# Opening loads, recast opening weights, a two-pass last projection, and tanh in place of sigmoid

## The chip, the cores and the metric

The kernel runs on all eight cores of one Trainium2 chip, one program for all of them. Each core has TensorE (matmuls, PE in the rows; its weight loads are PEld), VectorE (DVE), ScalarE (ACT), GpSimd (POOL) and SyncE (SP), which here only issues DMAs. The metric is device microseconds of the slowest core, as the median of several runs. Eight cores share four sequences: core c and core c + 4 each do one half of sequence c and no data passes between them.

## The reference

Two layers of a hybrid decoder, each of the form below, on x of 4 × 2048 tokens × 2048 channels:

```
h = rms_norm(x, pre_w)
za, zb, zc, zd, gate = split(h @ w_in)
ya = rwkv7(token_shift(za))        # delta-rule recurrence, 8 heads of 64
yb = window_attention(zb)          # window 128, sinks, ALiBi
yc = pooling(zc)                   # windows 2, 4, 8, 16
yd = spatial_gating(zd)            # 128 x 128 lower-triangular mixing
x = x + rms_norm((concat(ya, yb, yc, yd) * silu(gate)) @ w_out, post_w)
```

In the recurrent branch the part that the change touches is, per channel:

```
decay = exp(-exp(-0.5) * sigmoid(w0 + tanh(wd) @ w_up))    # as the kernel writes it; C0 = -exp(-0.5)
a = sigmoid(a0 + ad @ a_up)
kk = normalise(k * k_k);  k = k * (1 + (a - 1) * k_a);  b = kk * a
```

## The kernel before

Each core works through eight **units** of 512 tokens (four tiles of 128): four F units of layer 0, then S and R units of layer 1 in between and behind, in the order F0 F1 F2 S0 F3 S1 R2 R3. S units do only the part that the recurrence and the next blocks need. The last unit, number 7, is R3.

All engines walk one list, `STAGES`. It is made window by window: window w, of 72 slots, holds the recurrence of unit w (the "lane" steps z0, sv, post, for eight groups g, nine slots each), the second half of unit w − 1 (its last output projection, `O0` to `O7`, and the norm `o1`, `o2`, `o3` with the residual), and the first half of unit w + 1 (`ldn` load, `n1` square, `n2` scaling, `n3` transposes into `hT`, then projections and the preparation of the recurrence, `lo`, `lora`, `pa`, `pb`, `pc`). Window −1 is the opening, window 8 the end.

The big projections are cut into **groups** of 256 or 128 columns (`X0`, `A0a`, ..., `Q0`, `GA0`, `O7`). Each is one weight block of 1 MB (or half) in one of three buffers `wbuf`, and feeds one or two chunks `c` of 16 to 32 matmuls (lines 687 to 694). `dense` gives every group a window of slots, and `deal` spreads the chunks evenly between the lane steps. A chunk takes one of three rotating PSUM banks.

Weights come in fp32. The first time a layer needs a group, GpSimd's queue loads it with a cast to bf16 (`pool_cast`, line 1518) and SyncE's queue stores the bf16 block to `wsc` in HBM (line 1646); later units load that (`sp_load`, line 1591). `FIRST` holds the first use of each group. The buffer of group j may be filled again when group j − 3's matmuls are done and its store has landed.

SyncE and GpSimd run their queues in order: a DMA that waits holds everything behind it. GpSimd also raises variances to the power −0.5 for all norms (lines 1544, 1550, 1555), in the same order.

In the opening SyncE issues x0, the norm weight `pw`, the bf16 constants `cb`, x1 to x3, the small constants (signal `d_cst`), and the staged small weights (`d_stg`, lines 1624 to 1636). ScalarE, VectorE and TensorE wait for all of `d_cst` before anything else (`act_prog`, `dve_set`, `pe_prog`).

At the end, window 8, each group `O0` to `O7` is used for both its chunks, c = 0 (tiles 0 and 1) and c = 1 (tiles 2 and 3), before the next group; `o1` waits for the second chunk of `O7`. The residual is read back by gathers from `xs` (line 1575, GpSimd's queue) into `xres`, two buffers for four tiles.

The lora step (line 1051, 1053) evaluates a sigmoid, the steps after it exponentials (lines 1060 to 1070). The attention uses exponentials too (lines 1108, 1122), the gates SiLU (line 1029), the gating branch GELU (lines 1021, 1024), and the `lo` step a tanh (line 1045). ScalarE loads a table when the function it needs is not in the one it holds.

Of the kernel before, what the change touches and what calls it, by code (L numbers as in the profile page):

```python
# [47 lines left out]

def before(u, par=False, layer=False):
# [37 lines left out]
GNAMES = list(GCOLS)  # L87

# [10 lines left out]
def window(w):  # L99
# [40 lines left out]
    if light:  # L140
# [3 lines left out]
    for i, (a, b, c, d) in enumerate(post):  # L144
        put(a, w - 1, "ldo", i)
# [4 lines left out]
    if w < 0:  # L150
        pre = ((33, 34, 35, 36), (33, 34, 36, 37), (33, 34, 37, 38), (33, 34, 38, 39))
# [38 lines left out]
def dense(w):  # L190
# [30 lines left out]
def deal(w, s, small):  # L221
# [3 lines left out]
    for u, g, cnt, lo, hi in dense(w):  # L225
        for c in range(cnt):
# [9 lines left out]
    for t in range(NT):  # L236
# [6 lines left out]
        while todo:  # L243
            x = min((x for x in todo if x[0] <= t), key=lambda x: (x[3:5] != last, x[1]), default=None)
# [3 lines left out]
            last = x[3:5]  # L248
# [23 lines left out]
J = {ug: j for j, ug in enumerate(JL)}  # L272
FIRST = {}
for _j, (_u, _g) in enumerate(JL):
    FIRST.setdefault((lay(_u), _g), _j)
FIRSTC, LASTC, LASTIN = {}, {}, {}
for st in STAGES:
    if st[0] == "ch":
        FIRSTC.setdefault((st[1], st[2]), st[3])
        LASTC[st[1], st[2]] = st[3]  # L280
        if st[2][0] != "O":
# [50 lines left out]
OMU, OKA, NKK, MUF = 0, 13, 17, 21  # L332
NDC = 34
# [97 lines left out]
def build():  # L431
# [161 lines left out]
    d_cb, d_cst, d_stg = sig("dma_bf16_const", 16), sig("dma_const", 16), sig("dma_stage", 16)  # L593
# [5 lines left out]
    d_gx = [sig("dma_gather%d" % i, 16) for i in range(2)]  # L599
    d_o = [sig("dma_out%d" % i, 16) for i in range(2)]  # L600
# [49 lines left out]
    def first(u):  # L650
        return u == 0


    def pe_chunk(q, u, g, c, part, of):
# [4 lines left out]
        if part == 0:  # L659
            q.wait_ge(d_cast[j % NW], j)  # L660
            q.wait_ge(d_w[j % NW], j)
            if g[0] == "O":
# [19 lines left out]
        elif g[0] in "OCV":  # L682
            src = yT if g[0] == "O" else h
# [356 lines left out]
    def act_prep(q, kind, u, p=0, half=0):  # L1040
# [7 lines left out]
        if kind == "lora":  # L1048
            q.wait_ge(p_pr, u, p, "w")
            q.wait_ge(v_pr, pp[0], pp[1], "B")  # L1050
            e.activation(out=tw[:, :], in_=bank("LW", u, p)[:, :], func=AF.Sigmoid, bias=pc(u, W0 + p)).then_inc(*a_pr.hit(u, p, "sgw"))
            q.wait_ge(p_pr, u, p, "a")
            e.activation(out=tav[:, :], in_=bank("LA", u, p)[:, :], func=AF.Sigmoid, bias=pc(u, A0 + p)).then_inc(*a_pr.hit(u, p, "av"))
        elif kind == "pa" and half == 0:
# [74 lines left out]
    def act_norm(q, kind, u, i):  # L1129
        e = q.e  # L1130
        if kind in ("n1", "o1"):
# [7 lines left out]
            else:  # L1139
                q.wait_ge(a_ch, u, "O7", 1)  # L1140
# [635 lines left out]
```

## Time and profile before

| | |
|---|---|
| median of 3 runs | 2697.67 us (2683.66 to 2698.79) |
| profiled execution | 2710.09 us |
| its span, slowest core | 2708.6 us |
| spans of the eight cores | 2669.9 to 2708.6 us |
| TensorE busy | 2198.2 us, 81% |
| VectorE, ScalarE, GpSimd busy | 56%, 45%, 7% |
| moved by DMA | 393.12 MB, mean 145 GB/s |

Busy is the time in which an engine computes; waiting and issuing don't count. A share over the span is a mean over stages with different limits, so the stages are read from timelines and windows. The span runs from the first to the last instruction on the slowest core.

### The profile page before, as it was taken

To read this page: it belongs to the slowest core of one execution; us is meant where nothing else is said; L and a number is where in the kernel's file an instruction comes from. 1 tells how busy PE (TensorE), PEld (TensorE's weight loads), DVE (VectorE), ACT (ScalarE), POOL (GpSimd) and SP (SyncE) were. 2 spreads that over 40 slices of the span, in tenths; PEclk is the share of its full clock that TensorE was granted. 3 is DMA by queue.
4 is the path that set the end of the run, shared out by engine and by line. 5 is a ranking of instruction groups with operands and counts; after the bars stand their busy time and mean duration, and the time that the engine had idled before them with its cause. 6 is when DMAs were issued, how large, how long until landed. Compare 5 with 4: busy or idle time off the path is not lost.

```text
span 2708.6 us, 52093 instructions; the slowest of 8 cores (2669.9 to 2708.6 us)
## 1 busy us (share of the span) xinstructions
PE 2198.2 (81%) x18588; PEld 1399.9 (52%) x18588; DVE 1506.6 (56%) x3648; ACT 1221.4 (45%) x2094; POOL 177.1 (7%) x241
## 2 busy tenths in 40 slices
PE   1797888988879987789778977887788778998885
PEld 1354444755445764347544643475456444676454
DVE  1464565555565565655566566555655565566522
ACT  2343544326643456534444464454443544435622
POOL 1010000000000011000000000000001000010000
PEclk9897889998889999987788988998899789999997
DMA  8799336885223574556532332257349324894144
GB/s 211 148 173 201 111 81 150 196 256 178 71 87 106 172 242 102 133 114 189 165 116 78 140 94 94 94 164 240 113 111 209 112 76 123 180 266 153 63 141 155
DMA packets 60714, 393.12 MB, mean 145 GB/s; under 512 B 7088, under 2 KB 9392, under 8 KB 16048
## 3 DMA queue, kind: packets, MB, share of 16 engines
q1 hardware_dynamic: 48368, 305.91, 33.9%
q0 software_dynamic: 12096, 83.89, 17.9%
q8 instruction: 156, 2.56, 0.4%
q14 instruction: 94, 0.77, 0.1%
HBM read 364.61 MB, written 92.27 MB: 169 GB/s over the span
## 4 chain that ended last, share of the span: by engine, by line
PE 48%; DMA 15%; DVE 14%; ACT 11%; issue 10%; DVEq 1%; SPq 1%; ACTq 0%; POOL 0%; POOLq 0%
PE ps L694 23%; PE ps L687 12%; DMA wsc<-s_wbuf 4%; PE ps L796 2%; PE ps L800 2%; DMA s_wbuf<-w_in_p 2%; DMA s_xt<-x 2%; PE ps L790 2%; DMA s_xt<-xs,s_idx 1%; DVE s_mx L1406 1%; ACT s_Pt L1108 1%; DMA s_yT<-x 1%; DMA s_distF<-role_dist 1%; DMA s_wbuf<-w_out_p 1%; ACT L1029 1%
## 5 line engine op out<-in xcount | busy, mean ns | idle before, releaser
L694 PE MATMUL ps<-s_hT,s_wbuf 128*128 128x512 bf16 x4032 | 1031.1, 402 | 50.6 <-DVE s_carry L1221 11.5
L694 PEld LDWEIGHTS ps<-s_hT,s_wbuf 128*128 128x128 bf16 x4032 | 386.1, 102 | 477.3 <-issue 158.6
L687 PE MATMUL ps<-s_wbuf,s_yT 128*128 128x256 bf16 x3072 | 376.9, 281 | 10.6 <-DVE s_yT L1230 4.6
L1094 ACT CAST s_LTt<-ps 128x512 bf16<-128x512 f32 x384 | 225.0, 586 | 279.5 <-PE ps L796 277.4
L687 PEld LDWEIGHTS ps<-s_wbuf,s_yT 128*128 128x128 bf16 x3072 | 301.6, 101 | 53.8 <-issue 13.4
L1349 DVE TENSOR_TENSOR s_Zt<-ps,s_Zt 128x256 bf16<-128x256 f32 x448 | 187.7, 419 | 146.3 <-PE ps L790 132.4
L1352 DVE CAST s_Lt<-ps 128x512 bf16<-128x512 f32 x320 | 218.7, 683 | 4.3 <-PE ps L800 3.8
L790 PE MATMUL ps<-s_Zt,s_LTt 128*128 128x64 bf16 x1536 | 114.7, 200 | 115.1 <-DVE s_Zt L1349 56.7
L687 PE MATMUL ps<-s_wbuf,s_hT 128*128 128x256 bf16 x1536 | 188.5, 279 | 0.3 <-DVE s_ot L1422 0.3
L790 PEld LDWEIGHTS ps<-s_Zt,s_LTt 128*128 128x128 bf16 x1536 | 82.7, 101 | 178.0 <-issue 158.6
L687 PEld LDWEIGHTS ps<-s_wbuf,s_hT 128*128 128x128 bf16 x1536 | 149.7, 100 | 22.7 <-issue 2.4
L796 PE MATMUL ps<-s_LTt,s_Lt 128*128 128x128 bf16 x1280 | 134.0, 232 | 7.4 <-DVE s_Lt L1352 5.2
L1108 ACT ACTIVATE s_Pt<-ps,s_nm 128x256 bf16<-128x256 f32 (+1 forms) x192 | 88.5, 466 | 102.6 <-DVE s_nm L1408 102.1
L1038 ACT COPY s_o<-ps 128x512 f32<-128x512 f32 x96 | 56.3, 586 | 152.9 <-PE ps L687 152.9
L1550 POOL TENSOR_TENSOR s_grs<-s_gve,s_nhalf 128x4 f32<-128x4 f32 x48 | 64.7, 1347 | 923.2 <-DVE s_gve L1379 923.2
L1318 DVE SCALAR_TENSOR_TENSOR s_LR<-ps,s_beta,s_cb 128x256 bf16<-128x256 f32 (+1 forms) x256 | 97.4, 443 | 48.1 <-PE ps L740 47.6
L1406 DVE TENSOR_REDUCE s_mx<-ps 128x2 f32<-128x512 f32 (+1 forms) x96 | 64.7, 674 | 98.4 <-PE ps L856 76.4
L1431 DVE TENSOR_SCALAR s_nsm<-s_nsm 128x1 f32<-128x1 f32 x56 | 8.5, 152 | 192.5 <-ACT s_hT L1150 191.7
L800 PE MATMUL ps<-s_Lt,s_LTt 128*128 128x128 bf16 x1024 | 108.2, 233 | 0.0
L904 PE MATMUL ps<-s_cb,s_xt 128*128 128x128 bf16 x480 | 40.7, 251 | 82.1 <-DVE s_xt L1437 69.8
L1239 DVE TENSOR_TENSOR s_yT<-s_yT,s_sgt 128x512 bf16<-128x512 bf16 x72 | 30.7, 427 | 119.3 <-ACT s_sgt L1029 119.2
L1029 ACT ACTIVATE s_sgt<-ps 128x512 bf16<-128x512 f32 x96 | 57.4, 598 | 86.4 <-PE ps L694 85.9
(226 smaller groups left out, 3407.9 us busy)
## 6 DMA issues: line engine op xcount, KB each, us to landing
s_wbuf<-wsc SPq DMA_DIRECT2D x133, 1024.0 KB, 5.8
wsc<-s_wbuf SPq DMA_DIRECT2D x60, 1024.0 KB, 10.1
s_wbuf<-w_in_p POOLq DMA_DIRECT2D x44, 1024.0 KB, 11.1
s_xt<-x SPq DMA_DIRECT2D x22, 1024.0 KB, 8.5
s_wbuf<-w_out_p POOLq DMA_DIRECT2D x16, 1024.0 KB, 12.6
s_wbuf<-wsc SPq DMA_DIRECT2D x24, 512.0 KB, 4.7
s_pw<-pre_norm_w SPq DMA_DIRECT2D x8, 1024.0 KB, 10.8
xs<-s_xt SPq DMA_DIRECT2D x8, 1024.0 KB, 7.2
```

What stands on the lines that cost most here:

```text
L687: mm = e.matmul(P[:, ii * 256:(ii + 1) * 256], lhsT=src[:, k, i * 128:(i + 1) * 128], rhs=wt[:, k, :], start=(k == 0), stop=(k == 15))
L694: mm = e.matmul(P[:, :], lhsT=wt[:, k, c * 128:(c + 1) * 128], rhs=h[:, k, :], start=(k == 0), stop=(k == 15))
L790: mm = e.matmul(S2[:, hh * 64:(hh + 1) * 64], lhsT=lt[hh], rhs=Zt[k % 2][:, hh * 64:(hh + 1) * 64], start=True, stop=True)
L796: mm = e.matmul(S1[:, hh * 128:(hh + 1) * 128], lhsT=ll[hh], rhs=lt[hh], start=True, stop=True)
L800: mm = e.matmul(S0[:, hh * 128:(hh + 1) * 128], lhsT=lt[hh], rhs=ll[hh], start=True, stop=True)
L1029: e.activation(out=sgt[n % 2][:, :], in_=P[:, :], func=AF.Silu).then_inc(*a_ch.hit(u, g, c))
L1094: e.copy(out=LTt[k % 2][:, :, :].rearrange("p h t -> p (h t)"), in_=S1[:, :]).then_inc(*a_ln.hit(G, "LT", k))
L1108: ins = e.activation(out=Pt[e_][:, cc, c0:256], in_=P[:, cc * 256 + c0:(cc + 1) * 256], func=AF.Exp, bias=nm[i % 2][:, h:h + 1], accum_out ...
L1318: ins = e.scalar_tensor_tensor(out=LR[b][:, e_, pi, 0:nt], in0=P[:, pi * 256:pi * 256 + nt], scalar=beta[:, pr[pi], ch, e_:e_ + 1], in1=m2 ...
L1349: e.tensor_tensor(out=Zt[(k + 1) % 2][:, :], in0=S2[:, 0:256], in1=Zt[k % 2][:, :], op=ALU.add).then_inc(*v_ln.hit(G, "Z", k))
L1352: e.tensor_copy(out=Lt[k % 2][:, :, :].rearrange("p h t -> p (h t)"), in_=S0[:, :]).then_inc(*v_ln.hit(G, "L", k))
L1406: e.tensor_reduce(out=mx[:, h:h + 3:2], in_=Pv, axis=AX.X, op=ALU.max).then_inc(*v_at.hit(u, i, g, e_, "mx"))
```

## The change

The change has five parts.

1. **Opening loads.** x0 is followed at once by the small constants, then `pw`, `cb`, x1 to x3 and the lora weights; the casts of the first three groups leave GpSimd's queue only after its power for tile 1; the staged weights of pooling and gating wait for the first cast. The square, scaling and transposes of the tiles are interleaved.
2. **Opening weights unstored.** `X0`, `A0a`, `A0b`, `A1a`, `A1b` of layer 0 are cast for unit 0 without a store, and cast again and stored for unit 1.
3. **Opening order.** `X1` of unit 0 moves from window −1 to slots 0 to 25 of window 0; the lora steps of pairs 0 and 1 come earlier.
4. **Last projection in two passes.** For the last unit, c = 0 of `O0` to `O7`, then c = 1 of `O5`, `O6`, `O7` (still in the buffers) and of `P0` to `P4`, which are `O0` to `O4` loaded again. The gathers of the residual move to slots 36 to 39 of window 7, with two more buffers in `hT`; the stores go to GpSimd's queue.
5. **Sigmoid by tanh.** sigmoid(z) = (1 + tanh(z/2))/2, with the halves folded into constants (`HKK`, `OKA`, `C0`) and the ones into VectorE's products.

The diff, cut to its core:

```diff
+for _i in range(5):
+    GCOLS["P%d" % _i] = GCOLS["O%d" % _i]
...
     for p, u, t in ((2, w, 2), (3, w, 11), (0, w + 1, 48), (1, w + 1, 56)):
-        put(t + 2 * (p == 0), u, "lora", p)
-        for i, at in enumerate((3, 4)):
+        put(t + (1 if w < 0 and p == 0 else 2 * (p == 0)), u, "lora", p)
+        for i, at in enumerate((3, 4) if w >= 0 else (0, 0) if p else (1, 1)):
             put(t + at, u, "pa", p, i)
...
+    if w == NU:
+        post = ((None, 14, 15, 16), (None, 16, 17, 18), (None, 27, 28, 29), (None, 28, 29, 30))
...
+        if w == NU - 1:
+            put(36 + i, w, "ldo", i)
...
+        d += [(w - 1, "O%d" % i, (0,), 6, 12) for i in range(8)]
+        d += [(w - 1, g, (1,), 13, 25) for g in ("O5", "O6", "O7", "P0", "P1", "P2", "P3", "P4")]
+    d += [(w, "X1", 2, 0, 25)] * first(w)
...
+FIRST_ONLY = ("X0", "A0a", "A0b", "A1a", "A1b")
...
+KEPT = dict(FIRST)
+for _g in FIRST_ONLY:
+    KEPT[0, _g] = J[1, _g]
...
-            e.activation(out=tw[:, :], in_=bank("LW", u, p)[:, :], func=AF.Sigmoid, bias=pc(u, W0 + p)).then_inc(*a_pr.hit(u, p, "sgw"))
+            e.activation(out=tw[:, :], in_=bank("LW", u, p)[:, :], func=AF.Tanh, scale=0.5, bias=pc(u, W0 + p)).then_inc(*a_pr.hit(u, p, "sgw"))
...
-                q.wait_ge(a_ch, u, "O7", 1)
+                q.wait_ge(a_ch, u, *(("O7", 1) if u < NU - 1 else ("O7", 0) if i < 2 else ("P4", 1)))
...
-            e.tensor_tensor(out=tw[:, :], in0=te[:, :], in1=tw[:, :], op=ALU.subtract).then_inc(*v_pr.hit(u, p, "pw"))
+            e.scalar_tensor_tensor(out=tw[:, :], in0=te[:, :], scalar=-1.0, in1=tw[:, :], op0=ALU.add, op1=ALU.subtract).then_inc(*v_pr.hit(u, p, "pw"))
...
-        if FIRST[l, g] != j:
+        if not FIRST[l, weights(g)] <= j <= KEPT[l, weights(g)]:
             return
...
-        for j in range(NW):
-            pool_cast(q, j)
...
+                if st == ("n1", 0, 1):
+                    for j in range(NW):
+                        pool_cast(q, j)
...
+            elif kind == "o3" and a[0] == NU - 1:
+                store_tile(q, *a)
...
+    def sp_stage(q):
+
+        e = q.e
+        q.wait_ge(d_cast[0], 0)
...
-                if c == FIRSTC[u, g] and FIRST[l, g] == j:
+                if j == 0 and c == FIRSTC[u, g]:
+                    sp_stage(q)
+                if c == FIRSTC[u, g] and KEPT[l, weights(g)] == j:
                     W = GCOLS[g][1]
```

How the change moves instructions is seen at three places. The first is SyncE's queue at the start of the program, before:

```order
L1624 DMA s_xt<-x 128x2048
L1626 DMA s_pw<-pre_norm_w 128x2048
L1627 DMA s_cb<-cbf 128x2946
L1624 DMA s_xt<-x 128x2048
L1624 DMA s_o<-x 128x2048 x2
L1629 DMA s_pcol<-pcol 128x98
L1629 DMA s_sk<-attn_sinks 128x16
L1629 DMA s_flag<-role_flag 128x1
L1629 DMA s_idx<-role_rows 128x4
L1629 DMA s_distF<-role_dist 128x256
```

and after:

```order
L1669 DMA s_xt<-x 128x2048
L1672 DMA s_pcol<-pcol 128x98
L1672 DMA s_sk<-attn_sinks 128x16
L1672 DMA s_flag<-role_flag 128x1
L1672 DMA s_idx<-role_rows 128x4
L1672 DMA s_distF<-role_dist 128x256
L1674 DMA s_pw<-pre_norm_w 128x2048
L1675 DMA s_cb<-cbf 128x2946
L1669 DMA s_xt<-x 128x2048
L1669 DMA s_o<-x 128x2048 x2
```

The constants stand ahead of x1 to x3 (`s_xt` is x0 and x1, `s_o` x2 and x3). The second place is TensorE's opening, from the transposes of the tiles to the first lane step, before:

```order
L904 MATMUL ps<-s_cb,s_o 128x128 x32
L694 MATMUL ps<-s_hT,s_wbuf 128x512 x48
L691 MATMUL ps<-s_wbuf,s_hT 128x128 x64
L694 MATMUL ps<-s_hT,s_wbuf 128x512 x48
L706 MATMUL ps<-s_lora_t,s_wl 128x512
L708 MATMUL ps<-s_lora_t,s_wl 128x512
L694 MATMUL ps<-s_hT,s_wbuf 128x512 x12
L713 MATMUL ps<-s_cb,s_sq 128x2 x4
L720 MATMUL ps<-s_rkp,s_cb 128x512
```

and after:

```order
L931 MATMUL ps<-s_cb,s_o 128x128 x32
L721 MATMUL ps<-s_hT,s_wbuf 128x512 x32
L733 MATMUL ps<-s_lora_t,s_wl 128x512
L735 MATMUL ps<-s_lora_t,s_wl 128x512
L721 MATMUL ps<-s_hT,s_wbuf 128x512 x48
L733 MATMUL ps<-s_lora_t,s_wl 128x512
L735 MATMUL ps<-s_lora_t,s_wl 128x512
L721 MATMUL ps<-s_hT,s_wbuf 128x512 x36
L740 MATMUL ps<-s_cb,s_sq 128x2 x4
L747 MATMUL ps<-s_rkp,s_cb 128x512
```

The matmuls of `X1` (16 of the first 48 and the 64) are gone from here, and the lora matmuls of pair 0 stand before the `A0` groups, those of pair 1 before `A1`. The third place is ScalarE's end of the program, before:

```order
L1029 ACTIVATE s_sgt<-ps 128x512 x4
L1038 COPY s_o<-ps 128x2x256 x16
L1150 ACTIVATE s_hT,s_nsm<-s_o 128x16x128 x4
L1698 UNCONDITIONAL_BRANCH
```

and after:

```order
L1056 ACTIVATE s_sgt<-ps 128x512 x4
L1065 COPY s_o<-ps 128x2x256 x9
L1177 ACTIVATE s_hT,s_nsm<-s_o 128x16x128
L1065 COPY s_o<-ps 128x2x256
L1177 ACTIVATE s_hT,s_nsm<-s_o 128x16x128
L1065 COPY s_o<-ps 128x2x256 x6
L1177 ACTIVATE s_hT,s_nsm<-s_o 128x16x128 x2
L1760 UNCONDITIONAL_BRANCH
```

The squares of tiles 0 and 1 now lie between the copies of the second pass.

## Rows read from the trace of the kernel before

**Rows 1.** The page's head and busy time of each engine (share, instructions).

```profile
span 2708.6 us, 52093 instructions; the slowest of 8 cores (2669.9 to 2708.6 us)
...
PE 2198.2 (81%) x18588; PEld 1399.9 (52%) x18588; DVE 1506.6 (56%) x3648; ACT 1221.4 (45%) x2094; POOL 177.1 (7%) x241
```

**Rows 2.** Waits, first 70 us: who, released by whom: total us, times, longest.

```profile
ACT L1150 <- DMA s_distF<-role_dist: 44.5, 1, 44.5
```

**Rows 3.** Timeline of the opening: start, us, engine, line, instruction [idle before].

```profile
45.83 1.91 ACT L1150 ACTIVATE s_hT<-s_xt 128x2048 bf16<-128x2048 f32 x1
...
58.32 4.61 DVE L1437 SCALAR_TENSOR_TENSOR s_o<-s_o,s_nsm,s_pw 128x2048 bf16<-128x2048 f32 x2
...
66.30 10.52 PE L694 MATMUL ps<-s_hT,s_wbuf 128*128 128x512 bf16 x48 [1.31 <-ACT s_hT L1156]
76.66 3.74 PE L691 MATMUL ps<-s_wbuf,s_hT 128*128 128x128 bf16 x64
```

**Rows 4.** Tile view, loads of x2 and x3: issue times, then us to landing.

```profile
L1624 SPq DMA_DIRECT2D s_o<-x x2: 495/496/497, 3.3 to 3.9; - x2
...
DMA to landing us min/median/max: 35.4/36.7/38.0
```

**Rows 5.** Windows: stretch, length, busy of five engines, PEclk, DMA share, GB/s.

```profile
30.00:60.00 30.00, 3.32 (x31) 3.11 (x32) 7.57 (x15) 11.19 (x12) 4.30 (x4) 1.00 0.91 269
...
128.00:250.00 122.00, 111.46 (x968) 71.06 (x966) 70.97 (x192) 50.47 (x93) 10.34 (x15) 0.93 0.90 178
...
1860.00:1890.00 30.00, 22.21 (x196) 14.02 (x193) 20.82 (x32) 15.49 (x22) 1.65 (x3) 0.89 0.92 316
```

**Rows 6.** Line 772, first matmul of each lane step, units 0 and 4.

```profile
L772 PE MATMUL ps<-s_Hb,s_AR x18: 216/220/295, 127.9 to 451.7; 128*128 128x128 bf16 x18
...
L772 PE MATMUL ps<-s_Hb,s_AR x18: 216/219/294, 1436.5 to 1736.8; 128*128 128x128 bf16 x18
```

**Rows 7.** Tile view, casts issued in unit 0 up to 243 us, and their landing.

```profile
L1518 POOL DMA_DIRECT2D s_wbuf<-w_in_p x12: 527/530/579, 139.4 to 241.4; - x12
...
DMA to landing us min/median/max: 9.6/15.0/17.7
```

**Rows 8.** The page's DMA issues: count, KB each, median us to landing.

```profile
s_wbuf<-wsc SPq DMA_DIRECT2D x133, 1024.0 KB, 5.8
wsc<-s_wbuf SPq DMA_DIRECT2D x60, 1024.0 KB, 10.1
```

**Rows 9.** Groups on ScalarE, table loads: count | busy us, mean ns | idle before.

```profile
L1051 ACT ACT_TABLE_LOAD x31 | 39.8, 1283 | 34.6 <-PE ps L708 19.8 <-PE ps L706 14.1 <-DVE s_beta L1295 0.4
...
L1060 ACT ACT_TABLE_LOAD x24 | 30.8, 1283 | 37.5 <-DVE s_t_cs L1254 37.5
```

**Rows 10.** Timeline of ScalarE around the lo and lora steps of the last unit.

```profile
2192.12 0.47 ACT L1108 ACTIVATE s_Pt<-ps,s_nm 128x256 bf16<-128x256 f32 x1
...
2193.03 0.64 ACT L1045 ACTIVATE s_lora_t<-s_t_r 64x512 bf16<-64x512 f32 x1
...
2195.66 1.28 ACT L1051 ACT_TABLE_LOAD   x1
2196.96 0.69 ACT L1051 ACTIVATE s_t_w<-ps,s_pcol 128x512 f32<-128x512 f32 x1
```

**Rows 11.** Line 1051: who waited for it, us and times.

```profile
  PE ps L694: 5.2, 5
```

**Rows 12.** Timeline of TensorE, the last output projection.

```profile
2618.67 56.05 PE L687 MATMUL ps<-s_wbuf,s_yT 128*128 128x256 bf16 x512 [1.86 <-DVE s_yT L1230]
```

**Rows 13.** Chain of waits at the end: start us, us, what.

```profile
2690.09 7.10 DMA s_xt<-xs,s_idx
...
2702.01 2.29 DVE s_xt L1448
```

**Rows 14.** Tile view, loads of stored weights from 2612 us to the end.

```profile
L1591 SPq DMA_DIRECT2D s_wbuf<-wsc x6: 319/319/320, 2616.9 to 2653.8; - x6
...
DMA to landing us min/median/max: 4.7/5.2/7.5
```

More of the change, by code:

```diff
@@ L46, in beside_light, with first @@
     return u >= 0 and u + 1 < NU and not full(u + 1)
+def first(u):
+    return u == 0
 def before(u, par=False, layer=False):
@@ L87, with weights @@
 GNAMES = list(GCOLS)
+for _i in range(5):
+    GCOLS["P%d" % _i] = GCOLS["O%d" % _i]
+def weights(g):
+    return "O" + g[1] if g[0] == "P" else g
 FULL_ONLY = ("gn1", "gn2", "yt", "ldo", "o1", "o2", "o3", "S", "T", "V", "OT", "kp", "bd", "pm", "dn", "sg", "zp")
@@ L225, in deal @@
     for u, g, cnt, lo, hi in dense(w):
-        for c in range(cnt):
+        for c in range(cnt) if isinstance(cnt, int) else cnt:
             n = parts(u, g, c)
@@ L247, in deal @@
             todo.remove(x)
-            last = x[3:5]
+            last = x[3:5 + (w == NU)]
             got += x[2]
@@ L562, in xres @@
     def xres(u, i):
+        if u == NU - 1 and i >= 2:
+            return hT[(u + 1) % 2][:, 8 * (i % 2):8 * (i % 2) + 8, :].rearrange("p k t -> p (k t)").bitcast(F32)
         return yT[:, 8 * (i % 2):8 * (i % 2) + 8, :].rearrange("p k t -> p (k t)").bitcast(F32) if beside_light(u) else xt[i % 2][:, :]
@@ L599, in build @@
     d_gx = [sig("dma_gather%d" % i, 16) for i in range(2)]
+    d_end = sig("dma_last_out", 16)
+    d_gl = [sig("dma_last_x%d" % i, 16) for i in range(2)]
     d_o = [sig("dma_out%d" % i, 16) for i in range(2)]
@@ L1459, in dve_prog @@
                 dve_prep(q, kind, *a)
+                q.wait_ge(d_wl, "all")
+                e.tensor_copy(out=wl[:], in_=stg[0][:]).then_inc(*v_set.hit("wl"))
+            elif st == ("akrk", 0, 0):
+                dve_lane(q, kind, *a)
                 dve_stage(q)
@@ L1583, in sp_load @@
         l = lay(u)
-        if FIRST[l, g] == j:
+        f = KEPT[l, weights(g)]
+        if j <= f:
             return
@@ L1637, in sp_prog, with store_tile @@
         d_stg.mark("all")
+    def store_tile(q, u, i):
+        q.wait_ge(v_nm, u, i, "o3")
+        b = UNITS[u][1]
+        q.e.dma_start(out=rows(out_d, b - 2, i) if lay(u) else rows(xs_d[b % 2], b // 2, i), in_=xres(u, i)).then_inc(*(d_end if u == NU - 1 else d_o[i % 2]).hit(u, i))
+    def sp_prog(q):
+        e = q.e
+        sp_first(q)
         for st in STAGES:
@@ L1670, in sp_prog @@
                     e.dma_start(out=dst, in_=src).then_inc(*d_x[i % 2].hit(u, i, kind[2]))
-            elif kind == "o3":
-                u, i = a
-                q.wait_ge(v_nm, u, i, "o3")
-                b = UNITS[u][1]
-                e.dma_start(out=rows(out_d, b - 2, i) if lay(u) else rows(xs_d[b % 2], b // 2, i), in_=xres(u, i)).then_inc(*d_o[i % 2].hit(u, i))
+            elif kind == "o3" and a[0] < NU - 1:
+                store_tile(q, *a)
             elif kind == "z0" and a[1] == 0 and full(a[0]):
```

99 lines of the change are left out of this document (57 added, 42 removed).

## The prediction

> **What bounds the kernel now.** The span is 2708.6 us, and the run around it took 2710.1 us [rows 1]. That run is 12.4 us above the median of the shown runs, 2697.7. The sum below is made against 2710.1 and then subtracted from the median.
>
> I read first who waits in the opening, because the change touches the start, then the unit after it, then the end. ScalarE waits 44.5 us for a transfer of constants before it does anything [rows 2]. The timeline shows what follows: first square of the norm at 45.8, the last two scalings by the norm from 58.3 to 62.9, first projection matmul at 66.3 [rows 3]. So TensorE stands for 66 us, and what ends this is not the arithmetic but the queue: the last two tiles of x were issued at 3.3 and 3.9 us and took 35 to 38 us to land [rows 4], behind and beside three weight casts. In the windows the DMA engines are near full in the opening, and again at 0.90 from 128 to 250 us [rows 5].
>
> The first lane step of unit 0 is at 127.9 us and that of unit 1 at 451.7, so unit 0 takes 323.8 us; unit 4, which has the same work but reads weights already stored as bf16, takes 300.2 [rows 6]. Unit 0 loses some 24 us to its casts: twelve were issued in 102 us, one per 9.3 us, and each took 15.0 us to land [rows 7]; a stored group lands in 5.8 [rows 8].
>
> **The change part by part.**
>
> *First matmul: −30 us.* On SyncE's queue stand now x0, five small constants, the norm weight, the bf16 constants, then x1 to x3, and no cast is issued until GpSimd has done its power for tile 1. That is 5.7 MB of plain transfers. At 269 GB/s (30 to 60 us) they take 21 us; the best stretch of the trace, 316 GB/s, would give 18 [rows 5]. The three casts, issued at about 20 us, share the queue with the end of this, so I put x3 at 27 us. From it to the first matmul: square 1.9, statistics and power about 1.2, scaling 2.3 [rows 3], and 3.4 us from the end of the last scaling (62.9) to the matmul (66.3): 8.8, so 36 us. The weights of X0 are then due; a cast takes 15 us, issued at 20, so they land at 35: as late as the tiles, not later. Bounds: 32 and 42 us, gains of 34 and 24.
>
> *From there to the first lane step: −11.* It was 127.9 − 66.3 = 61.6 us. X1 leaves this stretch: 16 of the 48 matmuls of the first row and the 64 of the next, 3.5 + 3.5 = 7 us [rows 3]. The lora step of pair 0 moves ahead of the A0 groups, so its sigmoid and exponentials run under their 10.5 us of matmuls. Two table loads, 2.6 us, go too. But the order of ScalarE and VectorE now puts the exponentials of pair 1 ahead of the shift of its projections, and TensorE waits there for its three rotating banks, so I count only 1.5 us of the overlap. Bounds 7 (X1 alone) and 20 (the loads and all 10.5 of the overlap on top of it).
>
> *Unit 0 takes X1 in: +13.* It adds 7 us of matmuls and one cast pitch, 9.3 us, to the stretch where DMA is the pace; they run side by side, so the larger counts. The stores of A2a, A2b and X1, three of which lay before 127.9, now start behind SyncE's wait for the staged small weights, at the first lane step: 2.5 MB, 8 us at 316 GB/s, half of it beside idle DMA. Bounds 7 and 25 (all in series).
>
> *Recasting X0, A0a, A0b, A1a, A1b for unit 1: +4.* Five loads of 5.8 us become casts of 15, and their stores are added. They come late in unit 0, where DMA has room, and there are three buffers, so the transfers are covered by the groups ahead of them; what I charge is GpSimd, where a cast that waits for its buffer has the powers of the group norm queued behind it, for which VectorE and then TensorE wait. Bounds 0 and 15 (3 us for each). Without that cover it is the last rival below.
>
> *Sigmoid by tanh: −10.* Counted along ScalarE's program, 52 of its 175 table loads go: all 31 at the sigmoid, 17 of 24 at the first exponential [rows 9] and ten at the attention's, while five at SiLU and one or so elsewhere only change their predecessor and stay. That tanh shares the table of the exponentials is visible: it runs at 2193.0 after them without a load, and the sigmoid at 2195.7 needs one [rows 10]. That frees 67 us of an engine that is busy 45% of the span [rows 1], so most is slack. On TensorE, waits that ended with a sigmoid amount to 5.2 us on the projections [rows 11] and about as much elsewhere; I take 10. Bounds 0 and 25. On VectorE two plain products per pair become products with a constant in them, over the same elements, on an engine busy 56% [rows 1]: nothing.
>
> The page "ScalarE: Activation LUTs", section "What ACT_TABLE_LOAD costs", of the Trainium skill puts a switch at 2.66 us, a load of 1.283 and a drain of 1.38. The load agrees; of the drain this trace shows nothing, since the sigmoid starts 0.02 us after its load ends [rows 10]. By the page's figure the freed time and with it this term would double, to −20.
>
> *The end: −12.* The last projection runs 56.05 us without a pause [rows 12]; from its end at 2674.7 to the end of the span are 33.9 us, for copy, squares, four tiles of norm and residual, two gathers, of which one costs 7.1 on the chain, and the last store [rows 13]. Now two of the four tiles are done under the second pass, and the gathers lie in unit 7. What is left behind the last matmul: copy 0.7, square 1.95, statistics and power 1.0, then on VectorE two scalings and two additions, 9.7 with the gaps, and a store of about 5: 18.4. That saves 15.5. In return a 1 MB group serves 3.5 us of matmul, not 7: ten loads while the passes run, 300 GB/s. Here they took 4.7 to 7.5 us each, alone [rows 14]; with three buffers each has 7.0. At 316 GB/s a group takes 3.3 us, at 269 it takes 3.9, so ten loads lag by 0 to 4 us, and two stores of 1 MB fall into the second pass. I charge 3.5. Bounds −15.5 and 0 (loads at 5 us each).
>
> Sum: −30 − 11 + 13 + 4 − 10 − 12 = −46. 2710.1 − 46 = 2664 for the profiled run; 2697.7 − 46 = **2652 us** as median.
>
> **The rivals.**
> - Unit 0 gives the opening back: casts from X1 on pace it whatever the start, so the first two terms (41) less the +17 already charged, 24, go as well: 2676. For it: DMA at 0.90 there. Against: the casts begin 40 us earlier, and 4.5 MB of stores are gone before it.
> - The two passes wait for their loads: the last term is 0, 2664. For it: 300 GB/s is wanted where 316 is the best stretch. Against: two loads in flight were never tried in this stage.
> - Tanh frees only slack (the change doesn't do what it says): 2662.
> - Each removed switch frees ScalarE for as long again as its load, since the engine empties around it: the same share of twice the time, −20 for that term, 2642. Against: no gap is seen behind a load [rows 10]. This is the rule of the page named above.
> - Slower: recasts exposed in full. A cast of 15.0 and a store of 10.1 [rows 8] in place of 5.8 is 19.3 us, five times 97 instead of 4: 2745. It decides from half of it on: 50 of the 97 use up the sum. Against: in the stretch where all groups were cast so far, unit 0 lost only 24 us over a dozen of them.
>
> **How the numbers follow.** Chances: the forecast 0.60, with its own range 2632 to 2672; opening given back 0.13; passes waiting 0.10; tanh idle 0.07; drain 0.06; slower 0.04. The quoted range, 2622 to 2682, takes in the first four rivals and the terms' bounds as far as they can add up by chance; the fifth is left out. A measurement of this kernel tells about 1% from no change, 27 us. Faster than 2671: nearly all of the forecast (0.55), most of passes and idle tanh (0.13), the drain (0.06) and a part of the first rival (0.04), together 0.78. Slower than 2725: 0.04. The rest, 0.18, is the same.
>
> **What would show it.** First projection matmul at 36 us, and the wait of 44.5 near 10. First lane step at about 87, that of unit 1 near 423 (451.7 − 41 + 17, less what tanh gives). About 123 table loads and none at the line of the first lora tanh except after SiLU. A last stretch of two tiles, 18 us, and waits of TensorE for stored weights under 4 us in the passes. I am wrong if unit 0 takes over 350 us, if the wait for `s_wbuf` in the two passes is over 10 us, or if the distance from the first matmul to the first lane step stays at 60.

## The result, and the profile after

The changed kernel takes 2612.8 us (median of 4 runs, 2609.5 to 2614.7) against 2694.4 for the kernel before: a ratio of 0.970, 95% interval 0.967 to 0.973. That is 82 us less, 3.0%. The forecast was 2652 us with a range from 2622 to 2682: the direction was right, the size about half of what came, and the time lies 9 us below the range.

The page of the changed kernel, its head and busy times (before: [rows 1]):

```profile
span 2609.9 us, 51858 instructions; the slowest of 8 cores (2596.6 to 2609.9 us)
...
PE 2131.6 (82%) x18382; PEld 1382.1 (53%) x18588; DVE 1505.6 (58%) x3654; ACT 1146.4 (44%) x2033; POOL 181.4 (7%) x250
```

ScalarE has 61 instructions and 75 us less. Its timeline and TensorE's in the opening (before: [rows 2, 3]):

```profile
8.66 1.28 ACT L1177 ACT_TABLE_LOAD   x1 [8.66 <-DMA s_distF<-role_dist]
...
37.50 9.40 PE L721 MATMUL ps<-s_hT,s_wbuf 128*128 128x512 bf16 x31 [1.74 <-ACT s_hT L1183]
```

The wait for constants is 8.7 us, not 44.5. The first projection matmul is at 37.5, not at 66.3, and what it waits for is ScalarE's copy of the last transposes, not its weights. The loads of x2 and x3, issued at 5.4 and 6.0 us, landed after 17.4 and 20.7 us (before: [rows 4]); x3 is there at 26.7 us:

```profile
L1669 SPq DMA_DIRECT2D s_o<-x x2: 586/608/630, 5.4 to 6.0; - x2
...
DMA to landing us min/median/max: 17.4/19.1/20.7
```

The first lane steps of units 0 and 1 (before: [rows 6]), with the kernel's line 799 for 772:

```profile
L799 PE MATMUL ps<-s_Hb,s_AR x18: 216/220/295, 89.8 to 409.3; 128*128 128x128 bf16 x18
```

So far this is near the forecast: 87 us for the first lane step, which comes at 89.8. Unit 1 was forecast to start at 423 or somewhat earlier, and starts at 409.

At the end of the program, the last projection and the last loads of stored weights (before: [rows 12, 14]):

```profile
2524.87 49.07 PE L714 MATMUL ps<-s_wbuf,s_yT 128*128 128x256 bf16 x448 [1.85 <-DVE s_yT L1260]
2577.83 8.81 PE L714 MATMUL ps<-s_wbuf,s_yT 128*128 128x256 bf16 x64 [3.90 <-DMA s_wbuf<-wsc]
```

```profile
L1628 SPq DMA_DIRECT2D s_wbuf<-wsc x2: 319/320/320, 2567.0 to 2570.5; - x2
...
DMA to landing us min/median/max: 10.5/10.8/11.0
```

The last two loads took 10.8 us to land, about twice as long as the median before (5.2). TensorE waits 3.9 us for one of them, and the 64 matmuls behind that wait take 8.81 us where 448 before it took 49.07, 7.0 for 64. The windows show why, in TensorE's matmuls (in brackets) and the granted clock:

```profile
2530.00:2570.00 40.00, 40.00 (x369) 35.85 (x367) 7.76 (x6) 10.26 (x15) 1.77 (x3) 1.00 0.65 223
...
2578.00:2582.00 4.00, 4.00 (x24) 2.93 (x23) 0.00 (x0) 0.00 (x0) 0.00 (x0) 0.59 0.88 367
2582.00:2586.00 4.00, 4.00 (x38) 3.54 (x37) 0.00 (x0) 0.59 (x1) 0.00 (x0) 0.98 0.01 2
```

After 49 us of unbroken matmuls at the full 2.4 GHz comes the wait, and the first 4 us behind it run at a granted clock of 0.59, mostly the lower level of 1.2 GHz: 6 matmuls per us, not 9.2. Then the clock is back. So this wait cost more than it lasted. From the last matmul (2586.6) to the end (2609.9) are 23.3 us, not 18.4.

To compare stages, the start of each was read from the timelines of all eight cores of each profiled execution (first projection matmul, first lane step of each unit, last matmul, last instruction). The table has means over the cores, in us; the experiments in it are told below.

| stage | before | changed | tanh undone | tanh alone | X1 back | stored |
|---|---|---|---|---|---|---|
| to the first projection matmul | 65.7 | 36.9 | 36.3 | 66.5 | 36.3 | 36.2 |
| from it to the first lane step | 61.6 | 52.1 | 54.3 | 60.7 | 58.9 | 53.9 |
| unit 0 | 320.4 | 320.4 | 327.2 | 313.3 | 312.7 | 321.0 |
| units 1 to 6 | 1827.1 | 1788.1 | 1817.4 | 1789.4 | 1787.7 | 1784.0 |
| unit 7 and the last projection | 379.2 | 383.9 | 384.5 | 380.1 | 384.0 | 385.4 |
| behind the last matmul | 34.4 | 23.3 | 23.0 | 34.2 | 23.3 | 22.8 |
| span | 2688.5 | 2604.6 | 2642.7 | 2644.1 | 2602.9 | 2603.4 |

The opening gave 38 us (forecast 41), two of them by the tanh. What the forecast does not have are the 39 us of units 1 to 6, in which only the tanh changes anything once unit 1 has recast its five groups. One part of that has nothing to do with the change: in the profiled execution of before, four cores (0, 1, 4, 5) ran most of unit 3 at a granted clock of 0.81; the records of these cores hold that value itself, not a mix of two levels, for 153 to 157 us. The windows of cores 5 and 6 over the same 96 us show it in the column behind POOL's busy time:

```profile
1176.00:1272.00 96.00, 89.17 (x733) 57.82 (x731) 51.09 (x131) 41.87 (x69) 3.25 (x5) 0.81 0.61 166
...
1176.00:1272.00 96.00, 81.96 (x855) 62.16 (x854) 58.15 (x132) 51.30 (x79) 3.35 (x6) 0.98 0.60 194
```

Core 5 is busier and does 733 matmuls where core 6 does 855. Its unit 3 took 249 us, 227 on core 6, and in the changed kernel it takes 221 to 227 on all cores. No profile of an experiment below shows such a stretch. It makes 8 us of the 39 in the means: unit 3 takes 235.6 there, and 227.8 in the kernel before with the two passes alone.

### The profile page after: what moved, and what is told of

Its sections match the earlier page's. It is cut to its first block, busy times and chain, and to the rows that moved or that the text cites. A ratio compares the mean times of both kernels' runs of the same rounds, so it can differ in the third digit from the quotient of the medians.

```text
span 2609.9 us, 51858 instructions; the slowest of 8 cores (2596.6 to 2609.9 us)
## 1 busy us (share of the span) xinstructions
PE 2131.6 (82%) x18382; PEld 1382.1 (53%) x18588; DVE 1505.6 (58%) x3654; ACT 1146.4 (44%) x2033; POOL 181.4 (7%) x250
## 3 DMA queue, kind: packets, MB, share of 16 engines
q0 software_dynamic: 13392, 92.28, 19.4%
## 4 chain that ended last, share of the span: by engine, by line
PE 48%; DMA 15%; DVE 15%; issue 10%; ACT 10%; DVEq 1%; SPq 0%; POOL 0%; another core or an unknown queue 0%; ACTq 0%; POOLq 0%
PE ps L721 22%; PE ps L714 12%; DMA wsc<-s_wbuf 5%; DMA s_wbuf<-w_in_p 3%; PE ps L823 2%; DMA s_xt<-x 2%; PE ps L827 2%; DVE s_mx L1436 1%; PE ps L817 1%; ACT s_Pt L1135 1%; DMA s_wbuf<-w_out_p 1%; DVE s_xt L1467 1%; ACT L1056 1%; DMA s_xt<-xs,s_idx 1%; DVE s_Lt L1382 1%
## 5 line engine op out<-in xcount | busy, mean ns | idle before, releaser
L721 PE MATMUL ps<-s_hT,s_wbuf 128*128 128x512 bf16 x3851 | 978.2, 396 | 60.3 <-DVE s_carry L1251 10.1
L714 PE MATMUL ps<-s_wbuf,s_yT 128*128 128x256 bf16 x3072 | 368.4, 277 | 17.2 <-DMA s_wbuf<-w_out_p 7.1
L823 PEld LDWEIGHTS ps<-s_LTt,s_Lt 128*128 128x128 bf16 x1280 | 81.4, 102 | 13.1 <-issue 12.2
## 6 DMA issues: line engine op xcount, KB each, us to landing
wsc<-s_wbuf SPq DMA_DIRECT2D x60, 1024.0 KB, 11.2
```

The lines of the kernel that those rows point to most:

```text
L714: mm = e.matmul(P[:, ii * 256:(ii + 1) * 256], lhsT=src[:, k, i * 128:(i + 1) * 128], rhs=wt[:, k, :], start=(k == 0), stop=(k == 15))
L721: mm = e.matmul(P[:, :], lhsT=wt[:, k, c * 128:(c + 1) * 128], rhs=h[:, k, :], start=(k == 0), stop=(k == 15))
L823: mm = e.matmul(S1[:, hh * 128:(hh + 1) * 128], lhsT=ll[hh], rhs=lt[hh], start=True, stop=True)
```

## The experiments

The ratios are to the kernel before, run beside each kernel on the same chip; times in us worked out from them use 2692, near its median there (2689 to 2693). The changed kernel stands at 0.970, 80 us saved.

### Tanh undone, and tanh alone

```diff
-            e.activation(out=tw[:, :], in_=bank("LW", u, p)[:, :], func=AF.Tanh, scale=0.5, bias=pc(u, W0 + p))
+            e.activation(out=tw[:, :], in_=bank("LW", u, p)[:, :], func=AF.Sigmoid, bias=pc(u, W0 + p))
...
```

with the products and constants of part 5 undone too (the first run), and the same lines the other way in the kernel before (the second).

> The changed kernel with part 5 alone undone: sigmoid and its plain products again. Theory A (tanh is the large term: the middle units became shorter by some 40 us over all, because each of the 52 table loads lies ahead of work that TensorE waits for, and the clock falls after such a wait): 2613 + 35 to 45, about 2652 us. Theory B (tanh is worth the 10 us of the prediction, and the rest of the gain in the middle is the stretch of unit 3 at a granted clock of 0.81, which only the profile of before has): about 2623 us, with 175 loads again and the middle units no longer than now plus 10.

> The kernel before with part 5 alone: tanh in place of sigmoid. Theory A: 2694 - 40, about 2654 us, and no stretch at a granted clock of 0.81 is needed to explain it. Theory B: about 2684 us. If the 0.81 stretch of unit 3 is a matter of the chip and not of the change, it shows here too in some cores.

Ratio 0.987 (0.985 to 0.989) for the first, 0.987 (0.985 to 0.990) for the second. Undoing the tanh costs some 45 us (39 to 51 by that run's own interval), adding it alone brings 34 (28 to 40): theory A, by either road. In the means of the table it is 38 us between the changed kernel and the one without tanh: 2 ahead of the first lane step, 7 in unit 0, 29 in units 1 to 6.

The first of these kernels and the changed kernel both have core 4 as their slowest, so their rows compare directly. The page with the tanh undone:

```profile
span 2648.3 us, 51911 instructions; the slowest of 8 cores (2636.6 to 2648.3 us)
...
PE 2155.7 (81%) x18382; PEld 1391.7 (53%) x18588; DVE 1505.8 (57%) x3648; ACT 1222.1 (46%) x2094; POOL 181.8 (7%) x250
```

Against the page of the changed kernel, TensorE has the same 18382 matmuls in the record and is busy 24 us longer: the mean granted clock of the core, a mix of the two levels, is 0.912 there and 0.921 in the changed kernel. Over the eight cores it is 17 of the 38 us, with 0.915 and 0.920. The other part, 21 us over the eight cores, is waits. TensorE's waits that ScalarE ended, with the tanh undone (who, released by whom: total us, times, longest):

```profile
PE ps L817 <- ACT s_LTt L1121: 56.1, 35, 12.1
...
PE ps L721 <- ACT s_Pt L1135: 11.4, 10, 2.1
PE ps L721 <- ACT s_t_w L1078: 8.4, 5, 4.0
...
PE ps L897 <- ACT s_t_w L1078: 4.8, 2, 2.5
PE ps L721 <- ACT s_t_av L1080: 4.2, 3, 2.5
```

and in the changed kernel:

```profile
PE ps L817 <- ACT s_LTt L1121: 49.7, 27, 9.7
...
PE ps L721 <- ACT s_Pt L1135: 6.2, 6, 2.1
...
PE ps L721 <- ACT s_t_w L1078: 2.7, 1, 2.7
...
PE ps L897 <- ACT s_t_w L1078: 2.0, 2, 1.0
...
PE ps L721 <- ACT s_t_av L1080: 0.4, 1, 0.4
```

The sigmoid's own rows (`s_t_w`, `s_t_av`) lose 12.3 us, about what the prediction had counted. As much, 11.6 us, goes from work of ScalarE that is no sigmoid at all: the cast `s_LTt` of the lane, and the exponentials `s_Pt` of the attention. The longest wait of the first row, 12.1 and 9.7 us, has nothing to do with tables: it is ScalarE's wait for a load of x, told under unit 0 below. Its mean over the cores is the same in both kernels (11.2 and 11.6), and over the eight cores all waits that ended with the sigmoids lose 14 us, those that ended with `s_LTt` and `s_Pt` 11; others took 4 back.

The loads themselves, the groups of ScalarE with the tanh undone (31, 24, 33 and 43 at these lines in the kernel before too):

```profile
L1056 ACT ACT_TABLE_LOAD x43 | 55.2, 1283 | 49.3 <-PE ps L721 48.7
L1135 ACT ACT_TABLE_LOAD x33 | 42.3, 1283 | 60.2 <-DVE s_nm L1434 60.2
L1078 ACT ACT_TABLE_LOAD x31 | 39.8, 1283 | 39.0 <-PE ps L735 21.4 <-PE ps L733 11.1 <-DVE s_BT L1314 5.8
L1087 ACT ACT_TABLE_LOAD x24 | 30.8, 1283 | 35.2 <-DVE s_t_cs L1280 32.8 <-DVE s_Zt L1375 2.4
```

and in the changed kernel:

```profile
L1056 ACT ACT_TABLE_LOAD x38 | 48.8, 1283 | 38.5 <-PE ps L721 37.9
L1135 ACT ACT_TABLE_LOAD x25 | 32.1, 1283 | 39.8 <-DVE s_nm L1438 39.7
...
L1087 ACT ACT_TABLE_LOAD x7 | 9.0, 1283 | 13.5 <-DVE s_t_cs L1284 13.5
```

None is left at line 1078; 61 of 175 loads are gone, 78 us of ScalarE. What ended the idle time ahead of a load is read at the end of each row: at line 1078 it is TensorE's own lora matmul. The load starts when that input is there, so whoever waits for the result waits for the load too.

### The loads back, the tanh kept

```diff
...
+            e.activation(out=junk, in_=pc(u, W0 + p), func=AF.Sigmoid)
...
```

Behind the two tanh of each lora step stands a sigmoid of one column that nobody reads.

> The changed kernel with one more instruction in each lora step: behind the two tanh of a pair ScalarE takes the sigmoid of one column, whose result nobody reads. It puts back a table load there and one at the next exponential, with the arithmetic of the changed kernel. Theory A (the loads themselves are what the tanh saves, by what stands behind them on ScalarE): about 175 loads and 2645 to 2660 us, as with the whole sigmoid. Rival (the gain is in the changed products of VectorE or in tanh itself): 2613 to 2620 us.

Ratio 0.982 (0.980 to 0.983), 31 of the 80 us lost. Loads that serve nothing cost 31 us (21 in the means over the cores of the profiled executions), so the larger part is the loads, not the products or the tanh; VectorE's busy time is the same 1505 to 1506 us with the sigmoid, with the tanh and here. They cost less than the 45 of the whole sigmoid (38 in the means). With the same 175 loads, what differs is where the 31 of the first group stand, here behind both tanh:

```profile
L1082 ACT ACT_TABLE_LOAD x31 | 39.8, 1283 | 0.6
```

No idle time ahead of them: VectorE already works on the tanh's result while ScalarE loads. Over the eight cores TensorE's waits for `s_LTt` and `s_Pt` are 16 us longer than in the changed kernel, more than the 11 with the whole sigmoid, and its waits for the tanh are no longer at all. The clock hardly fell: the mean granted clock is 0.921, as in the changed kernel (0.920) and not as with the sigmoid (0.915), and TensorE is busy 6 us longer, not 17. So the loads alone bring back the waits for what stands behind them; the lower clock came back only with the waits for the sigmoid itself. That the place of the loads makes the 14 us between the two runs is read from these numbers; no run tested it by itself.

### The opening's two edits

The first three casts at the start of GpSimd's queue, the constants behind x3 on SyncE's queue, and both:

```diff
     def pool_prog(q):
         e = q.e
+        for j in range(NW):
+            pool_cast(q, j)
...
-                if st == ("n1", 0, 1):
-                    for j in range(NW):
-                        pool_cast(q, j)
```

```diff
             if i == 0:
-                for tl, src in ((pcol, pcol_d[:, :]), (sk, sink_d[0:1, :].partition_broadcast(128)), (flag, flag_d[:, :]), (idx, idx_d[:, :]), (distF, distF_d[:, :])):
-                    e.dma_start(out=tl[:], in_=src).then_inc(*d_cst.hit())
...
+        for tl, src in ((pcol, pcol_d[:, :]), (sk, sink_d[0:1, :].partition_broadcast(128)), (flag, flag_d[:, :]), (idx, idx_d[:, :]), (distF, distF_d[:, :])):
+            e.dma_start(out=tl[:], in_=src).then_inc(*d_cst.hit())
         for l in range(L):
```

> The changed kernel with the first three casts at the start of GpSimd's queue again, beside the loads of x. By the prediction's step (the transfers are the limit of the opening, and the casts held back give x2 and x3 the queue): x3 lands at about 38 us and the first projection matmul comes at 48, 2613 + 11 = 2624 us. Rival (the early constants do it all): first matmul at 37, 2613 us, or earlier, since the weights are there.

> The changed kernel with the five small constants behind x1 to x3 on SyncE's queue again. By the prediction's step (x3 sets the first matmul, at 27 + 9 us): ScalarE starts at 25 to 28 us instead of 9 and the four squares, 7.6 us, follow each other; first matmul at 45 to 48, 2613 + 10 = 2623 us. Rival (what is limited by transfers doesn't care for the order of small ones): 37 us, 2613.

> Both of the two runs before this one together: casts at the start and constants late. If part 1 is these two edits, the first matmul comes at about 62 to 66 us again, 2613 + 27 = 2640 us, more than either alone. If the parts are independent, the sum of the two single losses.

Ratios 0.979 (0.977 to 0.980), 0.976 (0.974 to 0.978) and 0.983 (0.980 to 0.985). ScalarE's first instruction and the first projection matmul, with the casts early:

```profile
26.40 1.28 ACT L1177 ACT_TABLE_LOAD   x1 [26.40 <-DMA s_distF<-role_dist]
...
51.28 9.45 PE L721 MATMUL ps<-s_hT,s_wbuf 128*128 128x512 bf16 x32 [1.36 <-ACT s_hT L1183]
```

with the constants late:

```profile
25.69 1.28 ACT L1177 ACT_TABLE_LOAD   x1 [25.69 <-DMA s_distF<-role_dist]
...
48.11 9.91 PE L721 MATMUL ps<-s_hT,s_wbuf 128*128 128x512 bf16 x32 [1.37 <-ACT s_hT L1183]
```

with both:

```profile
41.86 1.28 ACT L1177 ACT_TABLE_LOAD   x1 [41.86 <-DMA s_distF<-role_dist]
...
64.28 9.59 PE L721 MATMUL ps<-s_hT,s_wbuf 128*128 128x512 bf16 x32 [1.36 <-ACT s_hT L1183]
```

The means over the cores are 51.5, 48.2 and 64.3 against 36.9: 14.6 and 11.3 us for one edit, 27.4 for both, so they about add up, and together they are nearly all of the 28.8 us by which the first matmul came earlier. The time follows: 23, 15 and 33 us lost. With the casts early even the small constants, issued at 2 to 4 us, are late by 18 us, though they stand on another queue.

### X1 back in the opening

```diff
-    d += [(w, "X1", 2, 0, 25)] * first(w)
...
-    d += [..., (w + 1, "X1", 2, 33 if light else 48, 71)][:4 if w >= 0 else 3]
+    d += [..., (w + 1, "X1", 2, 33 if light else 48, 71)]
```

> The changed kernel with X1 of unit 0 back in the opening. By the prediction's terms: 8 us more ahead of the first lane step and 13 us less in unit 0, 2608 us. Theory C (unit 0 takes X1's matmuls in beside its waits, at 0 to 5 us): first lane step at 96 to 98 us, unit 0 shorter by no more than 5, 2616 to 2621 us.

Ratio 0.971 (0.969 to 0.973): no difference. The table says why: 6.8 us more ahead of the first lane step and 7.7 us less in unit 0. X1 costs about its own matmuls wherever it stands. Its cast is not quite free in unit 0: the wait for a load of x, told below, is 11.6 us there in the mean over the cores and 8.5 with X1 back in the opening.

### The opening groups stored from unit 0

```diff
-FIRST_ONLY = ("X0", "A0a", "A0b", "A1a", "A1b")
+FIRST_ONLY = ()
```

> The changed kernel with part 2 alone undone: the five opening groups are stored from unit 0 and loaded as bf16 in unit 1. The prediction charged 4 us for the recasts, and saw half of some 8 us of early stores as in the way. By it: 2613 - 4 to + 4 us, within the measurement. Theory C (the recasts are free, since unit 1's wait no longer than the stored loads did, and 4.5 MB of stores at 180 to 270 GB/s stand in the way of the casts of unit 0): unit 0 longer by 8 to 20 us, 2621 to 2633 us.

Ratio 0.971 (0.970 to 0.973): no difference, and none that would tell 0 from 4 us. By the stages it is neither the 4 us of the prediction nor theory C: the stores cost some 2 us ahead of the first lane step (53.9 for 52.1), the recasts nothing in unit 0 (321.0 for 320.4) or unit 1 (380.5 for 381.1).

### The end

Part 4 undone in the changed kernel, with its gathers and stores, and part 4 alone in the kernel before:

```diff
-        d += [(w - 1, "O%d" % i, (0,), 6, 12) for i in range(8)]
-        d += [(w - 1, g, (1,), 13, 25) for g in ("O5", "O6", "O7", "P0", "P1", "P2", "P3", "P4")]
+        d += [(w - 1, "O%d" % i, 2, 6, 25) for i in range(8)]
...
```

> The changed kernel with part 4 alone undone: last output projection in one pass, gathers in the last window, stores on SyncE's queue. Theory A (the end gave only 6 us, since the second pass waited 3.9 us for a load, ran its last 64 matmuls at a lower clock and the last store took 8 us): 2619 us, tail of 34 us. Theory B (the end is worth the 12 us of the prediction, and the last window became longer for another reason): 2625 us.

> The kernel before with part 4 alone. Theory A: 2694 - 6, 2688 us, with a tail of 23 us and a wait for a stored weight of 3 to 5 us in the second pass. Theory B: 2694 - 12, 2682 us.

Ratios 0.976 (0.972 to 0.979) and 0.998 (0.996 to 0.999): 14 us for undoing it, with bounds as wide as 4 and 25 by that run's own interval, and 6 us for it alone, 2 to 11. The profiles agree on the small value: unit 7 and the tail (all behind the last matmul) take 414.6 us with one pass and 407.2 with two, and 413.6 and 407.9 in the kernel before without and with part 4.

Two runs on what went missing at the end. First the last two stores on SyncE's queue; then, besides, the stores of tiles 0 and 1 held until the second pass of `P2` is done:

```diff
-            elif kind == "o3" and a[0] == NU - 1:
+            elif kind == "o3" and a[0] == NU - 1 and a[1] < 2:
+                q.wait_ge(p_ch, a[0], "P2", 1)
                 store_tile(q, *a)
...
-            elif kind == "o3" and a[0] < NU - 1:
+            elif kind == "o3" and (a[0] < NU - 1 or a[1] >= 2):
...
```

> The changed kernel with the last two stores (tiles 2 and 3) on SyncE's queue again. In the changed kernel the last store lands 4.1 us after its issue, and the drain of GpSimd at the end of the program lasts another 4.1 us. Theory A (the drain waits beyond the landing of GpSimd's own last DMA): the tail shrinks from 23.3 to 19 us, 2609 us. Rival (the end of the program costs the same whichever queue stored last): 2613 us, tail of 23.

> As the run before this one, and the stores of tiles 0 and 1 wait until the second pass of P2 is done, so that they don't run beside the last loads of stored weights. Theory A (the wait of 3.9 us and the lower clock behind it come from these two stores): no wait for stored weights over 1 us in the second pass, the last window 5 to 6 us shorter, 2603 us. Rival (the loads are late because a group lasts only 3.5 us of matmul): the wait stays, 2609 us.

Ratios 0.969 (0.968 to 0.971) and 0.968 (0.967 to 0.970). By the time neither can be told from the changed kernel, whose interval is 0.967 to 0.973; by the stage both did what theory A said, with 4.8 us less in the tail in both and 3.7 less in unit 7 in the second. The last stores of the changed kernel, on GpSimd's queue:

```profile
L1695 POOL DMA_DIRECT2D out<-s_hT x2: 531/554/576, 2596.1 to 2601.5; - x2
...
DMA to landing us min/median/max: 4.1/4.2/4.2
```

and of the first of these two runs, on SyncE's:

```profile
span 2609.7 us, 52064 instructions; the slowest of 8 cores (2590.3 to 2609.7 us)
...
L1695 SPq DMA_DIRECT2D out<-s_hT x2: 338/338/338, 2600.1 to 2605.4; - x2
...
DMA to landing us min/median/max: 3.9/3.9/3.9
```

In the changed kernel the last store lands at 2601.5 + 4.1 = 2605.6 and the program ends 4.3 us later, at 2609.9. On SyncE's queue it lands at 2605.4 + 3.9 = 2609.3, and the end is 0.4 us later. The tail is 18.5 us instead of 23.3. With the two other stores held back the projection runs through again:

```profile
2532.68 56.18 PE L714 MATMUL ps<-s_wbuf,s_yT 128*128 128x256 bf16 x512 [1.86 <-DVE s_yT L1260]
```

That is two passes over 16 groups, ten of them loaded on the way, in the time of one [rows 12]. Unit 7 and the tail take 399.0 us in this kernel, 8 less than in the changed one, and the mean span is 2594.4 against 2604.6; the slowest core, 2607.4, hides most of it.

## Why the prediction was too small

None of the prediction's three signs of being wrong came: unit 0 took 320 us, the wait for `s_wbuf` in the two passes was 3.9, and 52 us lay between the first matmul and the first lane step. None of the three looks at units 1 to 6, where most of the unforeseen gain is.

**First matmul, −30.** Right, by its own steps: x3 at 27 us (26.7), first matmul at 36 (36.9 in the mean). The 8.8 us from the one to the other were 10.8 on the profiled core (26.7 to 37.5): ScalarE was still copying transposes when x3 landed, and squared it from 28.3 on. That both edits are needed and about add up is shown by the runs.

**From there to the first lane step, −11.** It was −9.5: 6.8 are X1's, 2.2 the tanh's; of the overlap, counted as 1.5, little is left.

**Unit 0 takes X1 in, +13, and the recast, +4.** Mis-sized, and for a reason that lies further up: the sentence that unit 4 "has the same work" as unit 0, and that the 24 us between them are lost to casts. It doesn't have the same work. The windows of before over the two units, and their 512-column projection matmuls:

```profile
128.00:451.00 323.00, 267.14 (x2156) 158.01 (x2155) 188.71 (x487) 148.22 (x271) 23.37 (x34) 0.87 0.62 139
1436.00:1736.00 300.00, 247.71 (x2130) 149.16 (x2131) 182.38 (x478) 149.28 (x269) 15.12 (x19) 0.91 0.29 99
```

```profile
L694 PE MATMUL ps<-s_hT,s_wbuf 128*128 128x512 bf16 x590 | 152.8, 407 | 4.6 <-DMA s_wbuf<-w_in_p 1.8 <-ACT s_hT L1156 1.2 <-ACT s_Pt L1108 0.9
...
L694 PE MATMUL ps<-s_hT,s_wbuf 128*128 128x512 bf16 x526 | 134.7, 402 | 8.2 <-DVE s_ot L1422 2.7 <-DVE s_carry L1221 2.1 <-ACT s_Pt L1108 1.9
```

TensorE is busy 19.4 us longer in unit 0, with 64 more such matmuls, since unit 1 is an F unit, whose first half lies there, and unit 5 an S unit. For casts by name it waited 1.8 us, once, as the first row ends. A DMA share of 0.90 and a pitch of 9.3 us per cast say that the queue is full, not that anyone waits for it.

Who waits for it is not all in that row either. SyncE issued the first loads of x for unit 1 at 228.4 us, behind stores that waited for their casts, and they took 32 to 34 us to land, where the median of such loads is 8.5. ScalarE stood 8.6 us for the first of them, and TensorE 9.9 us for the cast `s_LTt` that stands behind it on ScalarE, its longest wait in the unit:

```profile
L1670 SPq DMA_DIRECT2D s_xt<-x x2: 455/588/722, 228.4 to 228.9; - x2
...
  ACT s_hT L1150: 8.6, 1
...
PE ps L790 <- ACT s_LTt L1094: 17.5, 7, 9.9
```

This wait is there on every core: 4.9 to 10.0 us before, 9.7 to 13.9 in the changed kernel. So the full queue does cost unit 0 something, but by this way and not as a pace, and far from 24 us; TensorE's idle time in the two windows differs by 3.6 us. No run removed it. In the changed kernel the casts of unit 0 were waited for 4.5 us:

```profile
L1552 POOL DMA_DIRECT2D s_wbuf<-w_in_p x22: 527/531/593, 100.8 to 374.7; - x22
...
  PE ps L721: 2.9, 1
  PE ps L714: 1.6, 1
```

So X1 costs 7.7 us, near the lower bound of the term, 7, and some 3 of them are the longer wait for x; the recast costs nothing that shows. The rival that unit 0 would give the opening back fell: 320.4 us before and after, with X1 in it.

**Sigmoid by tanh, −10.** This is the step that failed. Measured 34 to 45 us, outside the bounds of 0 to 25 with their intervals too. The prediction counted the waits that ended with a sigmoid, and those were sized well (12.3 us for 10). It called the rest slack, because ScalarE is busy 45% of the span. So it left out what stands behind a load on the same engine, 11.6 us more, and TensorE's clock. Of the 38 us between the two profiles of core 4, TensorE's busy time makes 24, for the same matmuls; its waits on the five rows above make another 24, and other waits took some of it back. Over the eight cores it is 17 for the busy time and 21 for all waits. What brings the clock down is open in one point: useless loads brought back the waits behind them and hardly the lower clock. The count of loads was off too: 52, where its own parts, 31, 17 and ten, make 58; 61 went: 31, 17 and 8 at lines 1078, 1087 and 1135, and the five at SiLU, which were to stay.

The rival that doubles a load's worth by a drain came nearest in size, and the rows don't bear it out. By the page "ScalarE: Activation LUTs", section "What ACT_TABLE_LOAD costs", of the Trainium skill a switch is worth 2.66 us; the trace has loads of 1.283 us and a gain of 34 to 45 us over 61 loads, 0.6 to 0.7 us each. The gain is about half of the loads' own time, not twice. No drain shows ahead of a load either: ScalarE stood 0.6 us in all before the 31 useless loads. The rival that the tanh frees only slack is refuted by both runs.

**The end, −12.** Measured 6 to 7 in the profiles. The sum of the tail, 18.4, was right to 0.1 for a store on SyncE's queue; the prediction had the store's move to GpSimd's queue in its description and priced it at nothing, and it costs 4.8. The 3.5 us charged for the passes were 3.9 of wait and 1.8 of slower matmuls. Its cause was named ("two stores of 1 MB fall into the second pass") and is shown by the run that holds them back.

In sum, over the means of the table, −83.9. The forecast of −46 lacked 28 from the tanh (38 by the changed kernel with and without it; 37 by the kernel before with and without it, once unit 3's stretch is taken off), 9 from unit 0, and 8 from the stretch at 0.81 that only before had; it had 5 too many in the opening, without the tanh's share there, and 6 at the end. That makes −80. Some 4 us stay unassigned; units 1 to 6 alone differ by as much, 1784 to 1789 us, among the ten profiles with the tanh and no added loads.

## What to carry to other kernels

A table load on ScalarE is not priced by the waits that end with the function it serves: sum the waits for everything that stands behind it on the engine, and compare TensorE's busy time and granted clock for the same matmuls. Before a queue is called the pace, read who waited for it, by name and one step further back: here TensorE waited 1.8 us for casts and 9.9 us behind a load of x that the casts had held up. Two stretches are comparable only if TensorE has the same work in both. Put the program's last store on the queue behind whose landing the program ended sooner (here SyncE's), and keep earlier stores out of a stretch that lives on loads.

## What was not expected of the hardware

- A program whose last DMA is on GpSimd's queue ended 4.3 us behind its landing, on SyncE's queue 0.4 us.
- The 61 table loads put back without use cost waits, but left the mean granted clock at 0.921; with the sigmoid, and as many loads, it was 0.915.
- Five small constants near the head of SyncE's queue landed 18 us later when three casts on GpSimd's queue ran beside them, as late as behind x1 to x3 on their own queue (17 us).
- GpSimd's power of a 128 × 1 column takes 0.55 us and took 2.66 where an addition of VectorE over 128 × 2048 elements had started 0.03 us ahead of it (2.63 in the kernel before, beside two scalings):

```profile
2590.11 0.55 POOL L1576 TENSOR_TENSOR s_nsm<-s_nsm,s_nhalf 128x1 f32<-128x1 f32 x1 [17.20 <-DVE s_nsm L1461]
2593.32 2.66 POOL L1576 TENSOR_TENSOR s_nsm<-s_nsm,s_nhalf 128x1 f32<-128x1 f32 x1 [2.66 <-DVE s_nsm L1461]
```

  The page "SBUF — State Buffer", section "Who interferes with whom", of the Trainium skill says that a VectorE instruction with two inputs in SBUF contends with a GpSimd instruction that reads SBUF, over a port pair that they share. The row agrees: the power ends 0.4 us after VectorE's 2.29. It was not tested by itself.
- Four of eight cores ran some 150 us at a granted clock of 0.81 in one execution of the kernel before, and none in the thirteen profiles of the others. What sets it off stays open.
